# The next expert's gather placed ahead of the last SwiGLU step's transposes, in a two-layer hybrid encoder step

**Profiler page.** How to read it: one execution, slowest core, us unless ns; L and a number is a source line. 1 busy time by engine, 2 the same in 40 slices (tenths; PEclk the granted TensorE clock), 3 DMA queues, 4 the chain that set the end, 5 groups by cost and what they waited for, 6 DMA issues and landing times.

```text
span 1816.1 us, 32209 instructions
## 1 busy us (share of the span) xinstructions
PE 1731.2 (95%) x13408; PEld 1538.1 (85%) x13408; DVE 1109.4 (61%) x1222; ACT 945.3 (52%) x1075; POOL 101.4 (6%) x152
## 2 busy tenths in 40 slices
PE   7999999899999999989889999999999999999997
PEld 6788868799999677968788889899888989898885
DVE  5166225355544226622526878788787878878797
ACT  2344333354433133533335767677676767677665
POOL 3000020020000000021010000000000000000000
PEclk9999879899999999969998999999999999999999
DMA  8125334054555522434256999999899999989991
GB/s 205 53 95 176 121 112 163 24 170 163 163 151 177 97 84 91 148 124 128 93 175 238 369 315 365 366 307 367 296 369 304 368 311 363 367 310 365 308 369 54
DMA packets 356674, 400.60 MB, mean 221 GB/s; under 512 B 24892, under 2 KB 329688, under 8 KB 356584
## 3 DMA queue, kind: packets, MB, share of 16 engines
q1 hardware_dynamic: 345488, 381.58, 63.9%
q0 software_dynamic: 6176, 15.27, 2.3%
q10 hardware_dynamic: 4920, 2.43, 0.4%
HBM read 387.66 MB, written 11.58 MB: 220 GB/s over the span
## 4 chain that ended last, share of the span: by engine, by line
PE 88%; ACT 5%; DVE 4%; issue 1%; DMA 1%; DVEq 0%; ACTq 0%; SPq 0%
PE ps L662 87%; ACT ring L1167 1%; DVE w_lo L1973 1%; ACT w_hi L1167 1%; PE ps L1096 1%; ACT low L1167 1%; ACT L1167 1%; ACT kvw_hi L1167 1%; DVE dw_lo L1547 1%; DVE ring L1838 1%; DVE acc L2026 0%; DMA ring<-in_ffd_w_dram 0%; DMA ring<-in_x_sample_dram 0%; PE ps L960 0%; DVE att L1845 0%
## 5 line engine op out<-in xcount | busy, mean ns | idle before, releaser
L1973 DVE TENSOR_TENSOR w_lo<-ring,w_hi 128x2048 fp32r<-128x2048 f32 x264 | 603.4, 2291 | 87.5 <-ACT w_hi L1167 79.7
L1167 ACT ACTIVATE w_hi<-ring 128x2048 fp32r<-128x2048 f32 x264 | 504.4, 1913 | 112.9 <-PE ps L662 112.8
L662 PE MATMUL ps<-w_hi,hg_hi 128*96 128x256 f32 x1408 | 396.3, 281 | 4.7 <-DVE w_lo L1973 3.2
L662 PE MATMUL ps<-w_hi,hg_lo 128*96 128x256 f32 x1408 | 394.6, 280 | 0.0
L662 PE MATMUL ps<-w_lo,hg_hi 128*96 128x256 f32 x1408 | 393.8, 280 | 0.0
L662 PEld LDWEIGHTS ps<-w_hi,hg_hi 128*96 128x96 f32 x1408 | 228.3, 162 | 10.5 <-DVE w_lo L1973 4.2
L662 PEld LDWEIGHTS ps<-w_lo,hg_hi 128*96 128x96 f32 x1408 | 227.4, 162 | 4.9
L662 PEld LDWEIGHTS ps<-w_hi,hg_lo 128*96 128x96 f32 x1408 | 228.7, 162 | 0.0
L1547 DVE TENSOR_TENSOR dw_lo<-ring,dw_hi 128x2048 fp32r<-128x2048 f32 (+1 forms) x54 | 113.1, 2095 | 112.4 <-ACT dw_hi L1167 112.4
L1167 ACT ACTIVATE low<-ps 96x256 f32<-96x256 f32 (+6 forms) x162 | 62.9, 396 | 185.5 <-PE ps L662 174.8
L1167 ACT ACTIVATE dw_hi<-ring 128x2048 fp32r<-128x2048 f32 (+1 forms) x54 | 94.6, 1753 | 100.3 <-PE ps L662 85.2
(11 more groups left out here) (296 smaller groups left out, 2718.4 us busy)
## 6 DMA issues: line engine op xcount, KB each, us to landing
ring<-in_moe_w_dram SPq DMA_DIRECT2D x264, 1024.0 KB, 7.1
ring<-in_ffd_w_dram SPq DMA_DIRECT2D x22, 1024.0 KB, 5.2
ring<-in_ffd_w_dram SPq DMA_DIRECT2D x16, 704.0 KB, 4.3
ring<-in_w_in_dram SPq DMA_DIRECT2D x14, 768.0 KB, 4.3
ring<-in_w_in_dram SPq DMA_DIRECT2D x8, 1024.0 KB, 5.3
ring<-in_xa_wk_dram SPq DMA_DIRECT2D x8, 1024.0 KB, 5.4
ring<-in_xa_wv_dram SPq DMA_DIRECT2D x8, 1024.0 KB, 5.5
ring<-in_xa_wq_dram SPq DMA_DIRECT2D x8, 1024.0 KB, 4.8
```

The lines of the kernel that those rows point to most:

```text
L662: return nc.tensor.matmul(out, lhsT, rhs, start=first, stop=last)
L1167: return nc.scalar.activation(out, in_, func, **kw)
L1973: V.tensor_tensor(view(w_lo, off, SLOT), view(ring, moe_slot(u) * SLOT, SLOT), view(w_hi, off, SLOT).bitcast(F32), ALU.subtract).then_inc( ...
```

**Timings so far.**

| | us |
|---|---|
| median of 3 runs | 1811.44 |
| the three runs | 1811.26, 1811.44, 1819.94 |
| the profiled execution | 1817.88 |
| its span, first to last instruction | 1816.1 |
| TensorE matmul busy in it | 1731.2 (95%) |
| VectorE busy | 1109.4 (61%) |
| ScalarE busy | 945.3 (52%) |
| mean granted TensorE clock | 0.966 |
| the experts' stretch | 982 to 1803 |

**Computes.**

```python
def moe(h, router, w1, w3, w2):
    logits = (h @ router).astype(jnp.float32)
    top_v, top_i = lax.top_k(logits, TOP_K)            # TOP_K = 2 of N_EXPERTS = 8
    gates = jax.nn.softmax(top_v, axis=-1)
    dense_gate = jnp.sum(jax.nn.one_hot(top_i, N_EXPERTS) * gates[..., None], axis=-2)
    out = jnp.zeros_like(h)
    for e in range(N_EXPERTS):
        out = out + dense_gate[..., e:e + 1] * (silu(h @ w1[e]) * (h @ w3[e])) @ w2[e]
    return out                                         # D_MODEL = 1024, D_FF = 2816
```

**Change tried.** On TensorE the next expert's gather goes ahead of `turn(STEPS - 1)`. On ScalarE and VectorE `act_hi(9)` and `act_lo(9)` go ahead of the last unit (32), and the next expert's unit 0 and the split of the gathered tokens go ahead of `act_hi(10)` and `act_lo(10)`. In the last expert the reordering is the same but for the gather and the next expert's unit. The six adds of `add_back` are no longer in two groups of three but one each after steps 3, 4, 5 (i = 0) and 7, 8, 9 (i = 1).

```diff
@@ tensor: expert @@
-                turn(STEPS - 1)
                 if not last_one:
                     gather(it + 2)
+                turn(STEPS - 1)
                 down(STEPS - 2)
                 down(STEPS - 1)
@@ scalar: expert @@
                 weight_hi(it, UNITS_E - 2)
                 silu(STEPS - 1)
+                act_hi(STEPS - 2)
                 weight_hi(it, UNITS_E - 1)
-                act_hi(STEPS - 2)
+                if not last_one:
+                    weight_hi(it + 1, 0)
+                    gather_hi(it + 2)
                 act_hi(STEPS - 1)
                 if not last_one:
-                    gather_hi(it + 2)
-                    for u in range(SPLITS):
+                    for u in range(1, SPLITS):
                         weight_hi(it + 1, u)
@@ vector: expert @@
-                    if last_one and s in (4, 8):
-                        add_back(s // 4 - 1)
+                    if last_one and s != 2 and s != 6:
+                        add_back(s // 6, (s + 1) % 4)
                 weight_lo(it, UNITS_E - 2)
                 multiply(STEPS - 1)
+                act_lo(STEPS - 2)
                 weight_lo(it, UNITS_E - 1)
-                act_lo(STEPS - 2)
+                if not last_one:
+                    weight_lo(it + 1, 0)
+                    gather_lo(it + 2)
                 act_lo(STEPS - 1)
                 if not last_one:
-                    gather_lo(it + 2)
-                    for u in range(SPLITS - 1):
+                    for u in range(1, SPLITS - 1):
                         weight_lo(it + 1, u)
@@ add_back @@
-            def add_back(i):
+            def add_back(i, t):
+                rows = TILES[t][1]
                 dve.wait_ge(y_back, 32 * (i + 1))
-                for t, (t0, rows) in enumerate(TILES):
-                    if i:
-                        dve.wait_ge(y1_added, 1)
-                    ins = V.scalar_tensor_tensor(out=acc[t], ...)
-                if i == 0:
-                    ins.then_inc(y1_added, 1)
-                else:
-                    link(ins)
+                if i:
+                    dve.wait_ge(y1_added, 1)
+                ins = V.scalar_tensor_tensor(out=acc[t], ...)
+                if t == 2:
+                    if i == 0:
+                        ins.then_inc(y1_added, 1)
+                    else:
+                        link(ins)
```

More of the change, by code:

```diff
@@ L2008, in expert @@
                     weight_lo(it, 3 * s + 3)
-                    if last_one and s in (4, 8):
-                        add_back(s // 4 - 1)
+                    if last_one and s != 2 and s != 6:
+                        add_back(s // 6, (s + 1) % 4)
                 weight_lo(it, UNITS_E - 2)
                 multiply(STEPS - 1)
+                act_lo(STEPS - 2)
                 weight_lo(it, UNITS_E - 1)
-                act_lo(STEPS - 2)
+                if not last_one:
+                    weight_lo(it + 1, 0)
+                    gather_lo(it + 2)
                 act_lo(STEPS - 1)
                 if not last_one:
-                    gather_lo(it + 2)
-                    for u in range(SPLITS - 1):
+                    for u in range(1, SPLITS - 1):
                         weight_lo(it + 1, u)
-            def add_back(i):
+            def add_back(i, t):
+                rows = TILES[t][1]
                 dve.wait_ge(y_back, 32 * (i + 1))
-                for t, (t0, rows) in enumerate(TILES):
-                    if i:
-                        dve.wait_ge(y1_added, 1)
-                    ins = V.scalar_tensor_tensor(out=acc[t], in0=y_in[0:rows, t, :], scalar=cols[0:rows, 9 - 3 * i + t:10 - 3 * i + t],
-                                                 in1=acc[t], op0=ALU.mult, op1=ALU.add)
-                if i == 0:
-                    ins.then_inc(y1_added, 1)
-                else:
-                    link(ins)
+                if i:
+                    dve.wait_ge(y1_added, 1)
+                ins = V.scalar_tensor_tensor(out=acc[t], in0=y_in[0:rows, t, :], scalar=cols[0:rows, 9 - 3 * i + t:10 - 3 * i + t],
+                                             in1=acc[t], op0=ALU.mult, op1=ALU.add)
+                if t == 2:
[3 more added lines that the diff above has]
+                        link(ins)
             for r in range(MAXR + 1):
```

**Estimate beforehand.** TensorE was taken to bound the experts' stretch, with 19.4 us idle, mostly waiting for `act_lo`. Gains of 15.3 + 2.1 + 3.4 = 20.8 us took 1811.4 to 1790.6 us, range 1786 to 1800.

**Effect.** Faster: a run takes 1.1% less time than it did.

| | before | after |
|---|---|---|
| median of the runs, us | 1811.38 (4 runs) | 1796.32 (4 runs) |
| the runs | 1811.26 to 1819.94 | 1793.76 to 1796.44 |
| profiled execution: span | 1816.1 | 1794.6 |
| first expert matmul at | 982.1 | 983.7 |
| from there to the end of the span | 834.0 | 810.9 |

The ratio is 0.9892, 95% interval 0.9872 to 0.9911, so the change takes off 1.1% (0.9 to 1.3%). The medians differ by 15.1 us, the spans by 21.5 us, and the stretch in which the change acts by 23.1 us. The last row of the table is what I compare from here on, and I call it the experts' stretch; it is the profile's span minus the start of the first matmul that reads the gathered tokens.

What follows compares the result with a forecast made beforehand.

Steps and rivals of the forecast that it cites:

- What bounds the kernel: Experts' stretch: TensorE sets the pace; its waits for `act_lo` and `weight_lo`, 19.3 us together, are all its open idle time.
- Part 1: Seven borders between experts: the new order removes the delay of `turn(10)`, 2.18 us each, 15.3 us in all.
- The walk: One border's new order timed on three engines from TensorE free at 1173.65; next expert's `up(0)` at 1185.25 instead of 1187.43.
- five could: New waits that might appear at a reordered border; none was expected, the tightest being `act_lo(10)`, 0.4 us ahead of `down(10)`.
- Part 2: Last expert, without a gather: `turn(10)` comes straight behind `down(8)`; gain 2.1 us.
- Part 3: Last expert's six adds, one per step instead of three together: TensorE's stalls there go, 3.4 us.
- The clock: Rival, chance 0.12: TensorE's clock drop behind one gap goes too, 1.6 us more, giving 1789.0 us.
- The median: Forecast time: the summed gain, 20.8 us, taken off the median of the runs before, 1811.4, giving 1790.6 us.
- the rival with a moved wait: Chance 0.12: `act_lo(10)` comes 1.4 us later, so `down(10)` waits 1.0 per border; gain 13.8, time 1797.6 us.
- The order did lift the wait: Answers a rival, chance 0.04: `turn(10)` really waited for something else, leaving only the adds' gain, 1808.0 us.
- Unit 0's load: Slower rival, chance 0.02: next expert's first weight DMA lands late on ScalarE ahead of `gather_hi`; at 36 us landing, 1825.6 us.

Runs made afterwards that it cites:

- late2: Changed kernel with two extra VectorE operations of 0.57 us each ahead of `gather_lo` at the seven borders; experts' stretch 815.9 us.
- gather_only: Changed border order, but `act_hi(9)` and `act_lo(9)` stay behind unit 32 and the adds stay as before; stretch 816.7 us, ratio to before 0.9895.
- border: Kernel before with the changed order on the three engines, adds still three at a time; experts' stretch 814.4 us, ratio to before 0.9878.
- adds: Kernel before with only the last expert's adds done one at a time, old order on all engines; experts' stretch 830.5 us, ratio 0.9981.
- swap: Kernel before with only `act_hi(9)` and `act_lo(9)` put ahead of unit 32 in all eight experts; experts' stretch 814.8 us, ratio 0.9873.
- swap_adds: Kernel before with `act_hi(9)` and `act_lo(9)` ahead of unit 32 and the adds split; stretch 811.3 us twice, ratios 0.9853 and 0.9865.
- latebig: Changed kernel with an Exp ahead of `act_hi(10)` and two VectorE operations ahead of `act_lo(10)` at seven borders; experts' stretch 821.6 us.
- idle2: Changed kernel with an Exp and a Silu ahead of `act_hi(10)`, one VectorE operation ahead of `act_lo(10)`; stretch 833.1 us, ratio to before 1.0010.

**Why the prediction was right or wrong, point by point.**

**What bounds the kernel: right.** TensorE's 19.3 us of waits were all there was to gain by waits, and they are gone.

**Part 1, 2.18 us at each border: right.** It is 2.24 (16.72 less 14.48). The walk, shifted to the new border (its 1173.65 is 1173.02 there), gives `turn(10)` at 1178.84, where it came at 1178.80; `down(10)` at 1181.83, and it came at 1181.78; `up(0)` at 1184.62, and it came at 1184.55. `act_lo(10)` was to end at 1181.27 and did at 1181.17. The step "five could" held: none of the five waits came. The margin of 0.4 before `down(10)` was 0.47, and `late2` shows that this is indeed where the next wait stands.

**Part 2, 2.1 us in the last expert: right.** It is 2.3, by `gather_only` less `border` (816.7 - 814.4), which differ in this wait alone. As a check, `border` without its clock term gives 19.6 - 1.6 = 18.0 for both parts; 7 x 2.24 + 2.3 is 18.0, and I had 17.4.

**Part 3, 3.4 us: right.** 3.5 by `adds`. Step 7's add came at 1754.30, and the load of its rows was issued from 1738.67 with a landing of at most 10.7: 4 us to spare, as worked out.

**The clock: the term that was left out of the sum.** I took the low clock behind one gap as an event of one execution, of which "nothing shows that the runs behind the median had it", and gave its going 0.12. Its 1.6 us are ScalarE's idle time before `gather_hi`, 7.09 at the third border less 5.46 at another. The low clock was in each of the four profiles of the old order, at the third border every time, and in none of the kernels without gaps of 2.0 us or more. The term of 1.6 us belonged in the sum, as an average even somewhat more (five falls in four profiles, one of them of 3.0 us). With it the sum is 20.8 + 1.6 = 22.4, and the stretch says 23.1; the remaining 0.7 is 0.4 in part 1 (7 x 2.24 = 15.7), 0.2 in part 2 and 0.1 in part 3. What misled me was to count gaps (seven of eight had no sequel) where the chance per execution was wanted. A fall cost 1.6 us (once 3.0), and it came behind 8 of the 40 gaps of 2.0 us and more, not behind each.

**The median: right in its range, and partly by luck.** It is 5.7 us off the forecast of 1790.6, and at 1796.3 it lies nearer to the 1797.6 of the rival with a moved wait, which did not happen; only the profile tells the two apart. I wrote that the median of 1811.4 lay below the profiled execution and that the sum could be taken off either. That is so for the sum, but the median of three was itself at the low end: larger sets gave 1813 to 1820. A profile of before at 1811.3 started the experts at 975.6, the changed kernel's at 1796.4 started them at 983.7, 8.1 us later in code that is the same. The measured 1796.3 is 15.1 below the first median; by the ratio over more runs (0.9884 of 1817.8) it is 21. A median of four with 9 us of spread tells a change of 20 us to a quarter of its size; the stretch, start to end in the profile, tells it to 0.1 us where the number of low clocks is the same.

**The rivals.** The wait did not move to `down(10)`, by 0.47 us. The order did lift the wait. Unit 0's load was there: ScalarE waited for TensorE before it and not for a DMA (the row at 1173.21).

**What I did not see.** I costed the gather's move as the means, since the diff has it first. My own walk had `act_lo(9)` done near 1173.0, ahead of the 1173.65 at which `turn(10)` was due without any gather between. From that line alone I could have had that the exchange of two neighbours is enough. `swap` and `swap_adds` show it.

**What to carry to other kernels.**

On engines that run strictly in their listed order, look at what stands directly ahead of the operation that ends a wait: here a subtraction of 0.35 us for which the busiest engine waited stood behind one of 2.3 us that nobody needed yet, and exchanging the two (and their like on ScalarE) was worth as much as moving a whole block of matmuls over the wait, and 2.3 us more in the last expert, where there is no such block. Walk the new order through with start times and write the margin at each hand-over, since the smallest of them is where the next wait appears. Work that has no deadline, as the six adds, goes in one piece per step where the slack is, not in groups.

**What the runs showed of the hardware that was not expected.**

TensorE's granted clock fell to 0.50 behind gaps of only 2.0 to 2.3 us, in 8 of 40 of them, and each fall cost 1.6 us, once 3.0; behind 26 gaps of 0.5 to 1.7 us it never did. With the old order it fell behind the third border's gap in all four profiles and behind one other gap of 28; why there was not settled.

The same dense code ahead of the experts took from 975.5 to 986.6 us in 14 profiles, with about half of the difference made in the first 45 us. The later starts go with more time at a granted clock of 0.50 ahead of the experts, 109 to 116 us against 102 to 106. The three programs with delays added at the borders (`late2`, `latebig`, `idle2`) all had the latest starts, 986.3 to 986.6, though the code ahead of the experts is the same in all of them. Why was not settled.
